# Reordering mask, turn and attention work on four engines of a fused transformer kernel

### Which function is being tuned?

```python
A = jnp.where(tri_strict, jnp.einsum('bhncd,bhnsd->bhncs', kb, k) * decay, 0.0)
Tm = lax.linalg.triangular_solve(A + eye, jnp.broadcast_to(eye, A.shape),
                                 left_side=True, lower=True, unit_diagonal=True)
u = jnp.einsum('bhncs,bhnse->bhnce', Tm, v * beta[..., None])
w = jnp.einsum('bhncs,bhnsd->bhncd', Tm, kb * jnp.exp(gc)[..., None])
attn = jnp.einsum('bhncd,bhnsd->bhncs', q, k) * decay
q_dec = q * jnp.exp(gc)[..., None]
...
# scan over chunks: v_new = u - w S; o = q_dec S + attn v_new; S = S exp(g) + k_tail^T v_new
...
# attention: rope on q, k; top-k of the index scores; per head:
logits = jnp.einsum('bqgrd,bqkgd->bqgrk', qg, k_sel).astype(jnp.float32) * (ATT_HD ** -0.5)
p = jax.nn.softmax(jnp.where(valid, logits, -jnp.inf), axis=-1).astype(v.dtype)
o = jnp.einsum('bqgrk,bqkgd->bqgrd', p, v_sel)
```

### What does the change do?

The masks and the copies of the inverse (`MTs`, `Ys`) move to another place in the arena, which the delta rule's other tiles use earlier, so the first three masks now wait for the last value transposes (`vT`, 16) and the last scaled queries. GpSimd scales the queries of groups 1 to 3 and does the first meta mask ahead of the masks, and the other three meta masks stay behind the first three masks. The turned blocks go on TensorE and ScalarE after the last two tiles of `gz`, two groups each, and not after all of them. In the attention ScalarE takes the exponential of a round ahead of its copy of the transposed probabilities. VectorE subtracts the low half of a gate's next-but-one block at the odd tile, and the ropes of the last four queries come in the first two rounds.

```diff
--- before.py
+++ after.py
@@ -513,7 +513,7 @@
     D, DT = at(2176, 17, P), at(4352, 17, P)
     dec, AT, nkb, kta, vb = [at(6528 + 2176 * j, 17, P) for j in range(5)]
     S1, S2 = at(17408, 8, P), at(18432, 8, P)
-    MTs, Ys = [at(23400 + 512 * j, 4, P) for j in range(3)], [at(24936 + 512 * j, 4, P) for j in range(3)]
+    MTs, Ys = [at(17408 + 512 * j, 4, P) for j in range(3)], [at(18944 + 512 * j, 4, P) for j in range(3)]
     metaMT, metaY = at(23040, P), at(23168, P)
 
     blocks, first_blocks = at(19456, 16, 16), at(19712, 16, 16)
@@ -1161,6 +1161,8 @@
         pool_l2(q, "gq", range(4, 8))
         pool_queries(q, groups[0])
         pool_blocks(q)
+        for g in groups[1:4]:
+            pool_queries(q, g)
         q.mark("delta_in")
 
 
@@ -1283,8 +1285,9 @@
                     pe_meta_a(q, {0: 1, 2: 2, 4: 4}[j])
                 if j in (3, 6):
                     pe_meta_b(q, {3: 2, 6: 4}[j])
-        for g in groups[0:4]:
-            pe_turn_blocks(q, g)
+                if j >= 6:
+                    pe_turn_blocks(q, groups[2 * j - 12])
+                    pe_turn_blocks(q, groups[2 * j - 11])
         pe_meta_a(q, 8)
 
     def act_base(q):
@@ -1296,8 +1299,9 @@
                 B.drop(("gz", j), ("gz", j))
                 if j in (2, 4):
                     act_meta(q, {2: 2, 4: 4}[j])
-        for g in groups[0:4]:
-            act_turn_blocks(q, g)
+                if j >= 6:
+                    act_turn_blocks(q, groups[2 * j - 12])
+                    act_turn_blocks(q, groups[2 * j - 11])
         act_meta(q, 8)
 
     def dve_base(q):
@@ -1367,19 +1371,17 @@
 
     def pool_mask(q, i):
         b, g = steps[i]
-        if i >= 3:
-            q.wait_ge(("ps", "y", i - 3))
+        q.wait_ge(*([("ps", "y", i - 3)] if i >= 3 else [("ps", "vT", 16), ("qd", 12)]))
         q.e.tensor_tensor(MTs[i % 3], AT[:, g[0]:g[-1] + 1, :], bc(cc(f"m{b}"), len(g)), ALU.mult).then_inc(*q.did(("mt", i)))
 
     def pool_inverse(q):
+        pool_meta_mask(q, 1)
         for i in range(3):
             pool_mask(q, i)
-        for b in (1, 2, 4, 8):
+        for b in (2, 4, 8):
             pool_meta_mask(q, b)
         for i in range(3, len(steps)):
             pool_mask(q, i)
-            if i < 6:
-                pool_queries(q, groups[i - 2])
 
     def act_inverse_turn(q, i):
         b, g = steps[i]
@@ -1487,7 +1489,7 @@
 
     def dve_scan(q):
         for r in range(2):
-            q.wait_ge(("ps", "S1", r), ("qd", 4), ("qd", 8))
+            q.wait_ge(("ps", "S1", r))
             q.e.tensor_copy(flat(S1[:, 4 * r:4 * r + 4, :]), B("S1", r)).then_inc(*q.did(("S1", r)))
             B.drop(("S1", r), ("S1", r))
         for c in range(2):
@@ -1746,6 +1748,7 @@
         dve_ropes(q, [(("aq", 0), aq[:, 0, :], cc("sinA", NM))])
         dve_low(q, W.at["aq", 2] + 2)
         dve_ropes(q, [(("aq", j), aq[:, j, :], cc("sinA", NM)) for j in range(1, 4)])
+        dve_low(q, W.at["aq", 3] + 2)
         q.mark("index")
 
     def dve_ropes_between(q):
@@ -1828,6 +1831,16 @@
     def act_attention(q, H, filler=iter(())):
         nm, N = H.name, len(H.items)
         for i in range(N + 5):
+            if i < N:
+                u, qt, nk = H.get(i)
+                s, pb = H.st[i % 4], H.Pb[i % 4]
+                src = H.L[i % 3][:, 0:nk] if u["bias"] is not None else B(nm, "qk", i)[:, 0:nk]
+                q.wait_ge(("top", nm, i))
+                if i >= 4:
+                    q.wait_ge(("ps", nm, "pt", i - 4))
+                q.e.activation(pb[:, 0:nk], src, ACT.Exp, bias=s[:, 0:1], accum_out=s[:, 1:2]).then_inc(*q.did(("exp", nm, i)))
+                if u["bias"] is None:
+                    B.drop((nm, "qk", i), ("exp", nm, i))
             if 0 <= i - 3 < N:
                 use, pt, ps = H.seen(i - 3), H.PT[(i - 3) % 3], B(nm, "pt", i - 3)
                 q.wait_ge(("ps", nm, "pt", i - 3))
@@ -1839,16 +1852,6 @@
                 j0, j1 = full[0], full[-1] + 1
                 q.e.copy(flat(pt[:, j0:j1, :]), ps[:, j0 * P:j1 * P]).then_inc(*q.did(("pt", nm, i - 3)))
                 B.drop((nm, "pt", i - 3), ("pt", nm, i - 3))
-            if i < N:
-                u, qt, nk = H.get(i)
-                s, pb = H.st[i % 4], H.Pb[i % 4]
-                src = H.L[i % 3][:, 0:nk] if u["bias"] is not None else B(nm, "qk", i)[:, 0:nk]
-                q.wait_ge(("top", nm, i))
-                if i >= 4:
-                    q.wait_ge(("ps", nm, "pt", i - 4))
-                q.e.activation(pb[:, 0:nk], src, ACT.Exp, bias=s[:, 0:1], accum_out=s[:, 1:2]).then_inc(*q.did(("exp", nm, i)))
-                if u["bias"] is None:
-                    B.drop((nm, "qk", i), ("exp", nm, i))
             if 0 <= i - 4 < N and H.get(i - 4)[1]:
                 u, o = H.get(i - 4)[0], (i - 4) // 2
                 q.wait_ge(("ps", nm, "o", o))
@@ -1908,10 +1911,9 @@
         for name, dst in GATED:
             for r in range(4):
                 for j in (2 * r, 2 * r + 1):
-                    if j % 2 == 0:
-                        dve_low(q, W.at[name, r] + 1)
-                    if n in (3, 5):
-                        next(between)
+                    if j % 2:
+                        dve_low(q, W.at[name, r] + 2)
+                    next(between, None)
                     q.wait_ge(("ps", name, j))
                     q.e.tensor_copy(dst[:, j, :], B(name, j)[:, 0:SEQ]).then_inc(*q.did((name, j)))
                     B.drop((name, j), (name, j))
@@ -1921,8 +1923,6 @@
                         dve_heads_split(q, NORMED.index(n - 2))
                     n += 1
                     yield
-        dve_low(q, W.at["wa", 1])
-        yield
 
     def act_branch_gates(q):
         n = 0
```

### What did one profiled run look like?

How to read it: one execution, slowest core, us unless ns; L and a number is a source line. 1 busy time by engine, 2 the same in 40 slices (tenths; PEclk the granted TensorE clock), 3 DMA queues, 4 the chain that set the end, 5 groups by cost and what they waited for, 6 DMA issues and landing times.

```text
span 1793.0 us, 26724 instructions
## 1 busy us (share of the span) xinstructions
PE 1771.8 (99%) x11347; PEld 1594.9 (89%) x11347; DVE 1388.2 (77%) x1635; ACT 1081.2 (60%) x1207; POOL 129.2 (7%) x141
## 2 busy tenths in 40 slices
PE   9999999999999999999999999999999999999997
PEld 8999999999988999998998888888888888888885
DVE  6895598577665766655687899988889898889897
ACT  7754455455534354444445787776777777777774
POOL 1454240000000100000120000000000000000000
PEclk9999999999999999999999999999999999999999
DMA  8341454656546645665462799999998999899993
GB/s 285 118 120 58 137 168 141 216 173 200 184 169 200 206 159 165 205 219 174 140 222 85 261 373 376 349 333 373 354 373 310 375 351 379 306 380 348 378 368 132
DMA packets 263592, 442.15 MB, mean 247 GB/s; under 512 B 11254, under 2 KB 135641, under 8 KB 263337
## 3 DMA queue, kind: packets, MB, share of 16 engines
q1 hardware_dynamic: 263464, 440.36, 70.6%
HBM read 436.89 MB, written 1.06 MB: 244 GB/s over the span
## 4 chain that ended last, share of the span: by engine, by line
PE 93%; DVE 4%; ACT 2%; issue 0%; DMA 0%; SPq 0%; DVEq 0%; ACTq 0%
PE bank L429 28%; PE bank L427 28%; PE bank L428 27%; DVE ring_r L417 1%; PE bank L3227 1%; ACT hi_ring L402 1%; PE bank L3144 1%; PE bank L2512 1%; PE bank L1344 1%; PE bank L1336 1%; DVE arena L919 1%; PE bank L1822 1%; PE bank L3351 0%; PE bank L2142 0%; PE bank L3352 0%
## 5 line engine op out<-in xcount | busy, mean ns | idle before, releaser
L417 DVE TENSOR_TENSOR ring_r<-ring,hi_ring 128x2048 fp32r<-128x2048 f32 x402 | 907.4, 2283 | 249.7 <-ACT hi_ring L402 249.7
L402 ACT CAST hi_ring<-ring 128x2048 fp32r<-128x2048 f32 (+1 forms) x404 | 757.5, 1903 | 139.9 <-PE bank L429 131.9
L427 PE MATMUL bank<-hi_ring,arena_r 128*128 128x512 f32 (+1 forms) x1526 | 569.0, 373 | 0.7 <-DVE ring_r L417 0.7
L428 PE MATMUL bank<-ring_r,arena_r 128*128 128x512 f32 (+2 forms) x1534 | 567.3, 370 | 0.0
L429 PE MATMUL bank<-hi_ring,arena_r 128*128 128x512 f32 (+1 forms) x1526 | 566.8, 371 | 0.0
L427 PE MATMUL bank<-ring_r,hi_ring 128*128 128x256 f32 (+1 forms) x1400 | 398.6, 285 | 0.0
L429 PE MATMUL bank<-ring_r 128*128 128x256 f32 (+1 forms) x1400 | 395.1, 282 | 0.0
L428 PE MATMUL bank<-ring_r,hi_ring 128*128 128x256 f32 (+1 forms) x1400 | 395.0, 282 | 0.0
L428 PEld LDWEIGHTS bank<-ring_r,arena_r 128*128 128x128 f32 (+1 forms) x1534 | 287.9, 188 | 51.4
L427 PEld LDWEIGHTS bank<-hi_ring,arena_r 128*128 128x128 f32 x1526 | 286.8, 188 | 52.2 <-DVE ring_r L417 2.4
L429 PEld LDWEIGHTS bank<-hi_ring,arena_r 128*128 128x128 f32 x1526 | 286.9, 188 | 50.3
(11 more groups left out here) (422 smaller groups left out, 1585.1 us busy)
## 6 DMA issues: line engine op xcount, KB each, us to landing
ring<-in_w_gu_moe SPq DMA_DIRECT2D x176, 1024.0 KB, 6.2
ring<-in_w_down_moe SPq DMA_DIRECT2D x88, 1024.0 KB, 5.4
ring<-in_w_in SPq DMA_DIRECT2D x31, 1024.0 KB, 5.7
ring<-in_w_gu_dense SPq DMA_DIRECT2D x22, 1024.0 KB, 5.2
ring<-in_w_up SPq DMA_DIRECT2D x16, 1024.0 KB, 5.6
ring<-in_w_down SPq DMA_DIRECT2D x16, 1024.0 KB, 5.1
ring<-in_w_in_a SPq DMA_DIRECT2D x10, 1024.0 KB, 5.8
ring<-in_w_down_dense SPq DMA_DIRECT2D x10, 1024.0 KB, 5.0
```

What stands on the lines that cost most here:

```text
L402: q.e.copy(hi_ring[:, b:b + m], ring[:, a:a + m]).then_inc(*q.did(("hi", of.tag, i)))
L417: q.e.tensor_tensor(ring_r[:, a:a + m], ring[:, a:a + m], hi_ring[:, b:b + m].bitcast(F32), ALU.subtract).then_inc(*q.did(("lo", of.tag, i)))
L427: q.e.matmul(ps, a[0], b[0], start=first, stop=False)
L428: q.e.matmul(ps, a[0], b[1], start=False, stop=False)
```

### How fast was the old version?

| | before |
|---|---|
| median of 3 runs (lowest to highest) | 1794.85 us (1794.46 to 1796.09) |
| profiled execution: time | 1794.85 us |
| profiled execution: span of its records | 1793.0 us |
| busy: TensorE, VectorE, ScalarE, GpSimd | 1771.8, 1388.2, 1081.2, 129.2 us |
| mean granted TensorE clock | 0.996 of full speed |

### What happened to the run time?

New time over old: 1.0054, so slower.

The changed kernel takes 1804.45 us (median of 5 runs, 1803.65 to 1809.61) against 1795.05 us for the kernel before (5 runs, 1794.46 to 1796.44): a ratio of 1.0054, 95% interval 1.0042 to 1.0066. It is 9.4 us slower. The profiled execution took 1806.83 us, 2.4 us over the median of its kernel, with a span of 1805.0 us against 1793.0 us, so the 12.0 us that the records show are more than the 9.4 us of the medians.

The account below looks back on a forecast made before the run. The prediction took TensorE itself as the bound where the change acts. Waits of +1.2 us (second meta mask) and +0.5 us (moved turns), with -0.1 us, gave +1.6 us: 1796.5 us, range 1794.0 to 1798.5.

Parts of the forecast that it names:

- the change could win nothing: Inverse and attention: TensorE is already busy throughout, so at most 0.16 us at the attention's end can be won.
- the wait of 0.16 us at the attention's end: End of the attention: TensorE's only idle time in the two stretches, 0.16 us, the most the change could win.
- the attention was priced at -0.1 us: Attention: earlier exponentials, weight subtractions and ropes shorten waits TensorE does not have; the sum has -0.1 us.
- The strongest case against the forecast: VectorE and GpSimd disturb each other; masks, substitution and first attention rounds each hold TensorE 1 to 2 us; near 1799 us; slower 0.10.
- a wait for the second meta mask, 1.2 us: Inverse: this mask queues behind three masks on GpSimd until near 128.7 us; TensorE wants it at 127.85; 1.2 us wait.
- The masks were priced at 1.96 us each: Inverse, GpSimd: three masks start after the last value transposes, about 122.3 us, and at 1.96 us each end near 128.2.
- the wait at the moved turns: Inverse, seventh gate tile: TensorE arrives about 140.4 us, VectorE's second block is there near 141.25; about 0.5 us wait.

### Why was the prediction wrong?

The forecast was 1796.5 us, 0.1% slower and inside the noise; the kernel took 1804.45 us against 1795.05, 0.54% slower, outside the range that was given (1794.0 to 1798.5 us).

**The main cause is the attention**, where VectorE's list was reordered. In the traces it grew from 64.82 us to 71.98 us, from its first products to its last. With the whole attention part of the change undone and the rest kept, it took 64.75 us and the kernel was within its interval of the kernel before (ratio 1.0007, 0.9998 to 1.0016). Two edits make the loss: the ropes of the last queries, moved into the first two rounds, and the weight subtractions, moved from the even to the odd tiles. In an early round both came one behind the other on VectorE, the subtraction from 267.87 us (2.2 us) and the ropes from 270.07 to 272.50 us, ahead of a maximum whose scores TensorE had finished at 266.9 us. Work on that maximum began 6.0 us behind the scores, against 0.1 us in the kernel before. The exponential and the copy behind it came late, and TensorE waited 0.56 and 2.18 us and ran at half clock until about 279 us. VectorE was busy all that time and not waiting for the ropes' swapped halves, which landed at 268.97 us; but the ropes, 1.34 us long in the kernel before, took 2.43 us beside GpSimd's products for the same queries. In later rounds the weight subtraction came just ahead of the subtraction that frees a head's bank, and TensorE waited 0.67 us for that bank in each of three rounds. With the ropes alone put back the attention took 68.85 us, and with the weight subtractions alone put back 69.02 us, some 3 us less by these traces, though each left or made another wait (1.40 us for a head's bank, 2.51 us for the copy). With both put back it took 64.75 us, with the exponential still ahead of the copy, and the kernel's ratio fell from 1.0054 to 1.0015 (1.0006 to 1.0024).

**Right: the change could win nothing.** TensorE was busy for 50.00 of 50.00 us in the inverse and for 67.84 of 68.00 us in the attention, and no kernel that was run beat the kernel before. Even the wait of 0.16 us at the attention's end, which was to go, stayed.

**Wrong, and the step that failed: the attention was priced at -0.1 us.** The prediction held that the earlier ropes, subtractions and exponentials only shorten waits that TensorE did not have. That counts what the moved work gains and not what it pushes back. On an engine that runs its list in order, work moved ahead of a maximum can delay it by all the time that it takes: here ScalarE's next exponential waited 5.30 us, and TensorE 0.56 and 2.18 us behind it. In place of -0.1 us the attention measured +7.16 us between the traces. The strongest case against the forecast did name the first attention rounds as one of the places, at 1 to 2 us each, but gave the whole too small a size and a chance of 0.10.

**Wrong: a wait for the second meta mask, 1.2 us.** None came. The masks were priced at 1.96 us each, a third of a row of three. Singly these took 1.29, 3.36 and 1.30 us in the kernel before, and the middle one had begun 0.07 us behind a weight subtraction of 2.29 us on VectorE. In their new place no weight subtraction ran beside them, they took 1.26 us each (3.79 us for three), and the meta mask was done at 127.2 us, ahead of TensorE's 127.8.

**Right in place, wrong in size: the wait at the moved turns.** It was put at 0.5 us and measured 1.92 us, with about 1.9 us more behind it, where TensorE ran at 1.2 GHz: 0.50 of the granted clock from 144 to 146 us. The sum took VectorE's blocks to start at 139.98 us, as before. They started at 141.74 us, since three short multiplications of the substitution went from 0.17, 0.18 and 0.19 us to 0.66, 1.02 and 1.03 us beside the masks. It was VectorE's work that paid for the masks' new place, and not the masks. With the turns moved alone, without the masks, the wait was about 0.3 us and the clock stayed full, so the size in the sum was that of this one edit; the two together cost 3.8 us in the trace. The Trainium skill, "SBUF — State Buffer", section "SBUF: two separate sides", says that a GpSimd instruction that reads SBUF and a VectorE instruction with two SBUF inputs take a shared pair of ports as a lock, and that whichever comes second waits for the whole of the first. The trace agrees: each of the three multiplications ended 0.03 to 0.04 us behind the end of a mask of 1.29 to 1.30 us, and the reductions between them, with one input, kept their 0.16 to 0.17 us.

**Left open: the clock near 230 us.** Between inverse and attention there is a stretch in which TensorE runs at half clock, beginning among 32 products of one column each; the way from the inverse's last meta product to the attention made 1.63 us of the difference between the traces. With ScalarE's copy put back ahead of the exponential, and nothing else undone, that way took 109.72 us, against 111.27 in the changed kernel and 109.64 before. That edit lies behind the stretch, so its length varies between executions, and its share of the 9.4 us is not settled. Nor is it settled by timing what the inverse's part costs: the traces show 3.8 us, while the kernel with only that part changed was 1.7 us slower in its medians, with an interval that reaches to zero.

### What carries over to other kernels?

A busy engine without waits does not make moves on other engines harmless: for each piece that moves, list what now stands behind it in its own engine's list and how late that becomes, and follow it to the first wait of the busy engine. When work moves beside another engine's, price the slowing of both, by rows in which that same pair ran together, and read such rows one by one: an average of three can hide one collision. A short wait can cost double, where the clock falls behind it.

### What did the runs show of the hardware?

The clock fell behind waits of about 2 us. After one wait of 1.92 us, and after two of 0.56 and 2.18 us a little apart, TensorE went to 0.50 of its clock (1.2 GHz) for some 3.4 us each time. After a wait of 1.68 us at the same product of the attention, in the kernel with the copy put back ahead of the exponential, it stayed at 1.00.

When VectorE and GpSimd met, the one that came second paid. A mask that began 0.07 us behind a weight subtraction of 2.29 us took 3.36 us, where its neighbours took 1.29 and 1.30 us. Three short multiplications that began while a mask ran grew from 0.54 to 2.71 us together, and the masks kept 1.29 to 1.30 us.
